# State-space core: the mask ahead of the state's update, and two convolution silus ahead of the first decays

## The chip, the cores and the metric

The kernel runs on one core of a Trainium2 chip. The metric is device microseconds of that core for one execution of the whole program; the time before is the median of three runs. Engines are named as the profile does: PE is TensorE, PEld its weight loads, DVE is VectorE, ACT is ScalarE, POOL is GpSimd, SP is SyncE, which issues the weight transfers.

## What is computed

The program runs a whole block: a recurrent and latent-attention layer, a state-space layer, then a second block with attention and a feed-forward part. The change lies in the state-space layer alone (1024 tokens, 4 groups of 8 heads with 64 columns each, 8 chunks of 128 tokens). Cut to what matters:

```
xbc = silu(causal_conv(x @ w_in[xbc], conv_w) + conv_b)      # per group: b, c and four x tiles
dt  = softplus(x @ w_in[dt] + dt_bias);  a_dt = dt * a_neg
xf  = x * dt
cs  = cumsum(a_dt) within each chunk of 128
decay[l, s] = exp(cs[l] - cs[s]) for s <= l, else 0
cb     = c @ b.T                                              # per chunk, 128 x 128
y_diag = (cb * decay) @ xf
states = b.T @ (xf * exp(cs[-1] - cs))
h_next = h * exp(cs[-1]) + states                             # carried from chunk to chunk
y_off  = (c @ h) * exp(cs)
y = y_diag + y_off + d_skip * x;  y = y * silu(z);  group norm;  y @ w_out
```

## The kernel before

The program is written per engine, and each engine's order is the order of its code; semaphores tie the engines together. Weights come in slabs of 128 x 1024 through a stage of two; GpSimd splits each into a high and a low part, and TensorE does three products for each weight tile (high by high, high by low, low by high), 24 pairs of 128x512 matmuls per slab, into PSUM banks in pairs that alternate. A pair of banks is free again when the engine that drains it has counted up `s_evac`.

**Ahead of the first core.** Slabs N_SSD to N_SSD+5 give the six tiles q = 0 to 5 of the first group (b, c, x0 to x3), N_SSD+6 the first z tile. VectorE's `conv_tile` (L2623, L2625) convolves a tile out of PSUM into CV[q % 2], a buffer of two, and so, from q = 2 on, first waits until ScalarE's `silu_conv` (L1867) of tile q - 2 is counted in `s_cs`. TensorE's product of slab n waits for the convolution of slab n - 2, which holds the same banks. Between the slabs TensorE also makes the sums of a_dt (L1230) and turns them (L1235). ScalarE takes their exponentials (L1873 to L1875), copies the turned sums (L1883), writes them to memory (L1885), reads two chunks' rows back to all partitions (`sum_rows`, L1880), and makes the first two chunks' decays (`decays`: eight Abs with a bias L1904, the rows of two chunks on L1880, one exponential L1909). Only then come the silus of q = 2 to 5, `silu_z` and the core.

**In a core.** `core` on TensorE, `core` on ScalarE and `group` on VectorE run steps that overlap three chunks. At step c TensorE makes cb and turns b and x of chunk c (L1134 to L1139), does a part of a z slab (L1117), then for chunk c - 1 the masked decays by xf (L1150, eight heads), c by state (L1152) and the new state's part (L1157, counted in `s_core`), then turns y rows of chunk c - 2 (L1165). Before L1150 it waits for `s_m`, which counts the masks, and for `s_b`, VectorE's chunk steps. VectorE at step c masks cb (L2708), scales x (L2711, L2713), waits for `s_core` of chunk c - 1, updates the state (L2718, L2719), adds the skip (L2665, four instructions), makes two row operations (`chunk_rows`, L2671, L2672) and multiplies decay by cb (`masked`, L2695) once the exponential is counted in `s_ex`. ScalarE at step c copies b's rows (L1928) and makes the decays of chunk c + 1; those of chunks 0 and 1 are made ahead of the core.

Of the kernel before, what the change touches and what calls it, by code (L numbers as in the profile page):

```python
# [10 lines left out]
ACT = mybir.ActivationFunctionType  # L11
AX = mybir.AxisListType

P = 128
# [11 lines left out]
CHUNKS = TOK // P  # L26
# [233 lines left out]
def program(nc, x_t, pos, w, vec, rows, consts, p_t, out):  # L260
    ctx = ExitStack()
    with ctx:
        base = [(nc.sbuf_base + 127) // 128 * 128]

        def place(at, name, shape, dt):
            n = int(np.prod(shape[1:])) * (2 if dt == BF16 else 4)
            t = nc.alloc_sbuf_tensor_at(name, shape, dt, offset=at)
            return t, at + (n + 127) // 128 * 128
# [5 lines left out]
        def sem(name):  # L274
            return ctx.enter_context(nc.semaphore(name))
# [32 lines left out]
        PS = ctx.enter_context(nc.psum_tensor("PS", [P, 8, HB], F32))  # L308
        pj_kept = nc.dram_tensor("pj_kept", (KT, P, TOK), F32, kind="Internal").ap()
        sums_kept = nc.dram_tensor("sums_kept", (CHUNKS * SSD_HEADS, P), F32, kind="Internal").ap()  # L310
# [5 lines left out]
        def flat(p):  # L316
            return pair(p).rearrange("p b t -> p (b t)")
# [42 lines left out]
        AV, at = place(at, "ssd_scratch", [P, HPG, P], F32)  # L360
# [48 lines left out]
        def head_square_at(k):  # L409
# [80 lines left out]
            c="centre_steps", cs="centre_sum", sq="squares", ss="square_sums", v="logarithm", rs="root",  # L490
# [88 lines left out]
        s_dta = sem("dt_steps_act")  # L579
        s_dtp = sem("dt_sums")  # L580
        s_cv = sem("ssd_conv_steps")
        s_cs = sem("ssd_conv_silus")
        s_av = sem("ssd_sums_stored_then_even_rows_loaded")
# [24 lines left out]
        def decay_place(c):  # L608
            return (2 - c) % 3
# [957 lines left out]
        def _(act):  # L1567
# [296 lines left out]
            def silu_conv(n, q, g):  # L1864
                act.wait_ge(s_evac[n % 2], (SSD_SLABS // 2) * g + n // 2 + 1)
                dst = BT[:, :] if q == 0 else CT[:, :] if q == 1 else XS[:, q - 2, :]
                nc.scalar.activation(dst, CV[:, q % 2, :], ACT.Silu).then_inc(s_cs, 1)  # L1867
# [9 lines left out]
            def sum_rows(n):  # L1877
                g, c = divmod(n, CHUNKS)
                rows = sums_kept[c * SSD_HEADS + g * HPG:c * SSD_HEADS + (g + 1) * HPG, :].rearrange("h l -> (h l)")
                act.dma_start(SR[:, n % 2, :, :].rearrange("p h l -> p (h l)"), rows.partition_broadcast(P)).then_inc(s_seg if n % 2 else s_av, 16)  # L1880

            act.wait_ge(s_dtp, 2)
            nc.scalar.activation(AV[:, 0:2, :].rearrange("p a b -> p (a b)"), PS[:, 7, 0:256], ACT.Copy).then_inc(s_dta, 1)  # L1883
            act.wait_ge(s_dta, 7)
            act.dma_start(sums_kept.rearrange("(q p) l -> p q l", p=P), AV[:, 0:2, :]).then_inc(s_av, 16)  # L1885
            act.wait_ge(s_av, 16)
            sum_rows(0)
            sum_rows(1)

            def decays(g, c):  # L1890
                n = CHUNKS * g + c
                if n % 2:
                    act.wait_ge(s_seg, 16 * (n // 2) + 16)
                else:
                    act.wait_ge(s_av, 16 * (n // 2) + 32)
                if c >= 3:
                    act.wait_ge(s_core, 8 * g + (c - 2))
                elif c == 2:
                    act.wait_ge(s_cs, 6 * g + 6)
                elif g:  # L1900
                    act.wait_ge(s_core, 8 * g)
                    act.wait_ge(s_gq, 3 * g)
                for h in range(HPG):
                    done = nc.scalar.activation(E[:, decay_place(c), h, :], SR[:, c % 2, h, :], ACT.Abs, scale=-1.0, bias=SUMS_A[:, c, g * HPG + h:g * HPG + h + 1])  # L1904
                done.then_inc(s_dtt, 1)
                act.wait_ge(s_dtt, n + 2)
                if n + 2 < CHUNKS * GROUPS:
                    sum_rows(n + 2)
                nc.scalar.activation(E[:, decay_place(c), :, :], E[:, decay_place(c), :, :], ACT.Exp, scale=-1.0).then_inc(s_ex, 1)  # L1909

            decays(0, 0)
            decays(0, 1)

            def silu_z(n, m, b, g):
                act.wait_ge(s_slab, SSD_SLABS * g + (n + 1))
                nc.scalar.activation(Z[:, m, :], flat(b), ACT.Silu).then_inc(s_evac[n % 2], 1)
# [75 lines left out]

            for q in range(2, 6):
                silu_conv(N_SSD + q, q, 0)
            silu_z(N_SSD + 6, 0, 0, 0)
            for g in range(GROUPS - 1):
                core(g)
# [121 lines left out]
            for m in range(4):  # L2119
                for step in range(SB_STEPS):  # L2120
                    if step < NU:
                        q0, T = SB_WIDE[step], NU * m + step
                        z, l = ZS[:, T % 3, :, q0:HB], SPF[:, T % 3, :, q0:HB]
# [16 lines left out]
                    if 1 <= step <= NU:  # L2140
                        q1, T1 = SB_WIDE[step - 1], NU * m + step - 1
                        a = ZS[:, T1 % 3, :, q1:HB]
# [97 lines left out]
            c = 4 * (FFN_BLOCKS - 1)  # L2240
# [57 lines left out]
        def _(dve):  # L2298
# [351 lines left out]
            def group(g, last=False):  # L2650

                def heads(x, c):

                    return x[:, c, bass.ds(g * HPG, HPG)].unsqueeze(2).to_broadcast([P, HPG, PDIM])

                def by_head(x):
                    return x.rearrange("p (h d) -> p h d", d=PDIM)

                def skip_and_turned(c, tiles=range(4)):
                    if c < 0:  # L2660
                        return
                    dve.wait_ge(s_yt, 8 * g + (c + 1))
                    for m in tiles:
                        x_c = XS[:, m, c * P:(c + 1) * P]
                        c_t(v.scalar_tensor_tensor(out=x_c, in0=x_c, scalar=VC[:, bass.ds(g * 4 + (VEC["ssd_d"] + m), 1)],  # L2665
                                                   in1=PS[:, turned_bank(c, last), m * P:(m + 1) * P], op0=ALU.mult, op1=ALU.add))
# [26 lines left out]
                def masked(c):  # L2693
                    dve.wait_ge(s_ex, 8 * g + (c + 1))
                    v.tensor_tensor(E[:, decay_place(c), :, :], E[:, decay_place(c), :, :], CB[:, :].unsqueeze(1).to_broadcast([P, HPG, P]),  # L2695
                                    ALU.mult).then_inc(s_m, 1)

                cv(v.memset(ST[:, :], 0.0)); cv.wait()
                for step in range(CHUNKS + 2):
                    c = step  # L2700
                    if c < CHUNKS:
                        if c == 0:
                            dve.wait_ge(s_cs, 6 * g + 6)
                        dve.wait_ge(s_cb, 8 * g + (c + 1))
                        dve.wait_ge(s_bk, 8 * g + (c + 1))
                        if c:
                            dve.wait_ge(s_m, 8 * g + c)
                        a_t(v.tensor_tensor(CB[:, :], PS[:, 4, 0:P], CN[:, C_UPTO, :], ALU.mult))  # L2708
                        if c >= 2:
                            dve.wait_ge(s_core, 8 * g + (c - 1))  # L2710
                        a_t(v.tensor_tensor(by_head(XF[:, c % 2, :]), by_head(PS[:, 5, :]), heads(DT, c), ALU.mult)); a_t.wait()  # L2711
                        if c + 1 < CHUNKS:
                            a_t(v.tensor_tensor(by_head(XFD[:, c % 2, :]), by_head(XF[:, c % 2, :]), heads(DS, c), ALU.mult)); a_t.wait()  # L2713
                    c = step - 1
                    if 0 <= c < CHUNKS:
                        dve.wait_ge(s_core, 8 * g + (c + 1))
                    if 0 <= c < CHUNKS - 1:
                        b_t(v.tensor_tensor(by_head(ST[:, :]), by_head(ST[:, :]), heads(DEC, c), ALU.mult)); b_t.wait()  # L2718
                        b_t(v.tensor_tensor(ST[:, :], ST[:, :], PS[:, 4, :], ALU.add)); b_t.wait()  # L2719
                    if step < CHUNKS - 1:  # L2720
                        skip_and_turned(step - 2)
                        chunk_rows(step - 1)
                    elif step <= CHUNKS:
                        dve.wait_ge(s_yt, 8 * g + (step - 1))
                        chunk_rows(step - 1)
                    if step < CHUNKS:
                        masked(step)
                    if last and step == CHUNKS:
                        half_lo(1, 0)
                        half_gate(2, 0)  # L2730
                    if last and step == CHUNKS + 1:
                        break
                    if step >= CHUNKS - 1:
                        skip_and_turned(step - 2)
                    if last and step == CHUNKS - 1:
                        half_gate(0, 0)
                        half_gate(1, 0)
                        half_lo(0, 0)
# [391 lines left out]
            b, c = FFN_BLOCKS - 1, 4 * (FFN_BLOCKS - 1)  # L3130
# [235 lines left out]
```

## Time and profile before

| | |
|---|---|
| median of 3 runs | 2706.81 us (2706.03 to 2709.93) |
| profiled execution | 2706.89 us |
| its span | 2705.1 us |
| TensorE busy | 2614.5 us, 97% |
| VectorE busy | 1643.3 us, 61% |
| GpSimd busy | 1146.6 us, 42% |
| ScalarE busy | 1022.9 us, 38% |
| share of the chain that ended last | TensorE 81%, VectorE 10%, ScalarE 5% |

The span is what the trace covers; the execution's time is about 1.8 us longer. An engine's busy share is over all stages. The state-space layer's part that the change touches lies between about 540 and 1300 us from the span's start: the tiles ahead of the first core up to 624, and the four cores at 624, 820, 1017 and 1213.

### The profile page before, as it was taken

Reading aid. Unit: us, or ns where it says so; the run is one execution under the profiler, and the core shown is the slowest. Engines: PE = TensorE matmul, PEld = TensorE weight load, DVE = VectorE, ACT = ScalarE, POOL = GpSimd, SP = SyncE. Lnnn points to the kernel's source line nnn. Section 1 sums busy time; section 2 is a strip of 40 time slices with the busy share of each in tenths; the row PEclk is TensorE's granted clock in tenths of the full one; section 3 lists DMA queues with packets and bytes.
Section 4 is the critical chain, followed back from the end, with each engine's and each line's share of the span. In section 5 each row is a group of like instructions: output and inputs, shape, how many; then the busy total and the mean of one; then the engine's idle time right before and its main releaser. Section 6 shows DMA issues by size and latency. Waiting matters only on the chain.

```text
span 2705.1 us, 32090 instructions
## 1 busy us (share of the span) xinstructions
PE 2614.5 (97%) x12240; PEld 2092.6 (77%) x12240; DVE 1643.3 (61%) x2024; ACT 1022.9 (38%) x1468; POOL 1146.6 (42%) x1422
## 2 busy tenths in 40 slices
PE   8999999989999999999999999999999999999998
PEld 7877878677787787887766777766888888888886
DVE  6636663756746746746877675675355556555556
ACT  2537871523404304304276666574211111111132
POOL 4633435431342432441442122224556666655653
PEclk9999999999999999999999999999999999999999
DMA  3110003121112112111230000002111111111312
GB/s 136 51 47 32 16 24 109 63 88 55 63 47 78 47 55 71 55 47 55 71 141 30 24 32 24 32 24 94 47 47 47 55 57 53 47 49 53 117 47 78
DMA packets 44817, 156.27 MB, mean 58 GB/s; under 512 B 4928, under 2 KB 5312, under 8 KB 44672
## 3 DMA queue, kind: packets, MB, share of 16 engines
q1 hardware_dynamic: 31392, 110.11, 12.3%
q10 hardware_dynamic: 13280, 44.17, 4.6%
q8 instruction: 98, 1.61, 0.2%
q14 instruction: 47, 0.39, 0.0%
HBM read 141.55 MB, written 12.71 MB: 57 GB/s over the span
## 4 chain that ended last, share of the span: by engine, by line
PE 81%; DVE 10%; ACT 5%; issue 3%; POOL 1%; ACTq 0%; DMA 0%; DVEq 0%; POOLq 0%
PE PS L787 36%; PE PS L1467 13%; PE PS L1493 10%; PE PS L1117 3%; PE PS L1150 2%; PE PS L1024 2%; PE PS L1515 2%; PE PS L923 1%; PE PS L1152 1%; PE PS L1378 1%; PE PS L1157 1%; PE PS L937 1%; PE PS L1339 1%; DVE sb_softplus L2983 1%; PE PS L1356 1%
## 5 line engine op out<-in xcount | busy, mean ns | idle before, releaser
L640 POOL CAST w_hi<-w_stage 128x1024 fp32r<-128x1024 f32 x130 | 145.5, 1119 | 1101.3 <-PE PS L787 770.8
L643 POOL TENSOR_TENSOR w_lo<-w_stage,w_hi 128x256 fp32r<-128x256 f32 x520 | 498.1, 989 | 10.4
L787 PE MATMUL PS<-XH,w_hi 128*128 128x512 f32 x1216 | 386.8, 399 | 16.6 <-DVE ssd_conv L2625 10.8
L787 PE MATMUL PS<-XL,w_hi 128*128 128x512 f32 x1216 | 377.5, 392 | 0.0
L787 PE MATMUL PS<-XH,w_lo 128*128 128x512 f32 x1216 | 376.4, 391 | 0.0
L787 PEld LDWEIGHTS PS<-XH,w_hi 128*128 128x128 f32 x1216 | 223.7, 189 | 70.2 <-issue 19.9
L787 PEld LDWEIGHTS PS<-XL,w_hi 128*128 128x128 f32 x1216 | 229.6, 189 | 49.3
L787 PEld LDWEIGHTS PS<-XH,w_lo 128*128 128x128 f32 x1216 | 229.5, 189 | 49.1
L714 POOL TENSOR_TENSOR w_lo<-w_stage,w_hi 128x256 fp32r<-128x256 f32 x260 | 220.7, 856 | 0.0
L710 POOL CAST w_hi<-w_stage 128x256 fp32r<-128x256 f32 x260 | 126.6, 490 | 185.6 <-PE PS L1467 108.2
L1467 PE MATMUL PS<-raw_hi,w_hi 128*128 128x512 f32 x512 | 158.0, 390 | 0.0
L1467 PE MATMUL PS<-raw_hi,w_lo 128*128 128x512 f32 x512 | 157.6, 389 | 0.0
L1467 PE MATMUL PS<-raw_lo,w_hi 128*128 128x512 f32 x512 | 157.6, 389 | 0.0
L1493 PE MATMUL PS<-ffn_u_hi,w_hi 128*128 128x512 f32 x392 | 152.5, 389 | 0.0
L1493 PE MATMUL PS<-ffn_u_lo,w_hi 128*128 128x512 f32 x392 | 152.5, 389 | 0.0
L1493 PE MATMUL PS<-ffn_u_hi,w_lo 128*128 128x512 f32 x392 | 152.5, 389 | 0.0
L3087 DVE TENSOR_TENSOR H<-H,PS 128x512 f32<-128x512 f32 x140 | 96.0, 685 | 77.0 <-PE PS L1493 77.0
L3028 DVE SCALAR_TENSOR_TENSOR ffn_t<-PS,root 128x1024 f32<-128x1024 f32 x32 | 39.2, 1225 | 154.3 <-PE PS L1467 145.1
L2205 ACT ACTIVATE ffn_t<-ffn_t 128x1024 f32<-128x1024 f32 x32 | 34.0, 1061 | 240.1 <-DVE ffn_t L3028 240.1
L1467 PEld LDWEIGHTS PS<-raw_hi,w_hi 128*128 128x128 f32 x512 | 96.1, 188 | 20.3 <-issue 0.5
L1467 PEld LDWEIGHTS PS<-raw_hi,w_lo 128*128 128x128 f32 x512 | 96.1, 188 | 19.9
L1467 PEld LDWEIGHTS PS<-raw_lo,w_hi 128*128 128x128 f32 x512 | 96.1, 188 | 19.9
(468 smaller groups left out, 5547.9 us busy)
## 6 DMA issues: line engine op xcount, KB each, us to landing
w_stage<-w SPq DMA_DIRECT2D x202, 512.0 KB, 3.3
ssd_sum_rows<-sums_kept ACTq DMA_DIRECT2D x32, 512.0 KB, 3.6
H<-x_t ACTq DMA_DIRECT2D x8, 512.0 KB, 8.2
pj_kept<-ple_proj_tiles ACTq DMA_DIRECT2D x8, 512.0 KB, 2.6
h_kept<-H ACTq DMA_DIRECT2D x8, 512.0 KB, 3.0
H<-h_kept ACTq DMA_DIRECT2D x4, 1024.0 KB, 4.9
out_t<-out_tiles SPq DMA_DIRECT2D x16, 256.0 KB, 2.1
x_again<-x_t ACTq DMA_DIRECT2D x12, 256.0 KB, 3.1
```

Of the source, the lines that this page charges most:

```text
L640: nc.gpsimd.tensor_copy(w_hi[:, slot, :, :], w_stage[:, slot, :, :]).then_inc(s_w_hi, 1)
L643: nc.gpsimd.tensor_tensor(w_lo[:, slot, k:k + 2, :], w_stage[:, slot, k:k + 2, :], w_hi[:, slot, k:k + 2, :].bitcast(F32), ALU.subtract).t ...
L710: nc.gpsimd.tensor_copy(ring(w_hi, e), src).then_inc(s_eh.sem, 1)
L714: nc.gpsimd.tensor_tensor(ring(w_lo, e), src, ring(w_hi, e).bitcast(F32), ALU.subtract).then_inc(done, count)
L787: mm = nc.tensor.matmul(outs[:, half, :], wt[:, slot, k, :], a[:, k - first, half * HB:(half + 1) * HB], start=(k == whole[0] and wt is w_ ...
L1024: mm = nc.tensor.matmul(PS[:, 2 * (n % 2) + half, :], wt[:, n % 2, k, :], a[:, k, half_cols(half)], start=(k == 0 and wt is w_hi and a is ...
L1117: mm = nc.tensor.matmul(PS[:, half, :], wt[:, n % 2, k, :], a[:, k, half * HB:(half + 1) * HB], start=(k == 0 and wt is w_hi and a is XH), ...
L1150: nc.tensor.matmul(PS[:, 2, 64 * h:64 * h + 64], E[:, decay_place(c), h, :], XF[:, c % 2, 64 * h:64 * h + 64], start=True, stop=True)
L1467: mm = nc.tensor.matmul(PS[:, 2 * (c % 2) + half, :], ring(wt, e + k // 2, k % 2), a[:, k, half * HB:(half + 1) * HB], start=(k == 0 and w ...
L1493: mm = nc.tensor.matmul(PS[:, BANK[j], :], ring(wt, e + i, k), a[:, ACTS_AT[j], k, :], start=(j not in BEFORE and k == 0 and wt is w_hi an ...
L1515: mm = nc.tensor.matmul(PS[:, 4 + 2 * e + half, :], ring(wt, e0 + k // 2, k % 2), a[:, t, half * HB:(half + 1) * HB], start=(first and wt ...
L3087: v.tensor_tensor(dst, dst, src, ALU.add).then_inc(s_dr, 1)
```

## The change

Two moves, no computation is changed. On VectorE the call `masked(c)` goes from behind the row operations of a step to behind the scaling of x, ahead of the wait for `s_core` and the state's update. On ScalarE the copy of the turned sums, their write and the first rows' reads go behind the silu of q = 3, and the two first decays behind the silu of q = 4; the silu of q = 5 follows them.

```
@@ ScalarE, ahead of the first core
             def sum_rows(n):
...
-            act.wait_ge(s_dtp, 2)
-            nc.scalar.activation(AV[:, 0:2, :].rearrange("p a b -> p (a b)"), PS[:, 7, 0:256], ACT.Copy).then_inc(s_dta, 1)
-            act.wait_ge(s_dta, 7)
-            act.dma_start(sums_kept.rearrange("(q p) l -> p q l", p=P), AV[:, 0:2, :]).then_inc(s_av, 16)
-            act.wait_ge(s_av, 16)
-            sum_rows(0)
-            sum_rows(1)
-
             def decays(g, c):
...
-            decays(0, 0)
-            decays(0, 1)
-
             def silu_z(n, m, b, g):
...
             for q in range(2, 6):
                 silu_conv(N_SSD + q, q, 0)
+                if q == 3:
+                    act.wait_ge(s_dtp, 2)
+                    nc.scalar.activation(AV[:, 0:2, :].rearrange("p a b -> p (a b)"), PS[:, 7, 0:256], ACT.Copy).then_inc(s_dta, 1)
+                    act.wait_ge(s_dta, 7)
+                    act.dma_start(sums_kept.rearrange("(q p) l -> p q l", p=P), AV[:, 0:2, :]).then_inc(s_av, 16)
+                    act.wait_ge(s_av, 16)
+                    sum_rows(0)
+                    sum_rows(1)
+                if q == 4:
+                    decays(0, 0)
+                    decays(0, 1)
             silu_z(N_SSD + 6, 0, 0, 0)
@@ VectorE, group()
                             a_t(v.tensor_tensor(by_head(XFD[:, c % 2, :]), by_head(XF[:, c % 2, :]), heads(DS, c), ALU.mult)); a_t.wait()
+                        masked(c)
                     c = step - 1
...
                         chunk_rows(step - 1)
-                    if step < CHUNKS:
-                        masked(step)
                     if last and step == CHUNKS:
```

ScalarE ahead of the first core, before: behind the dt copies (L1875) stand the copy of the turned sums, both decays, a table load, and then the four silus of x tiles (`ssd_x<-ssd_conv`).

```order
L1875 ACTIVATE ssd_dt<-PS 128x256
L1883 ACTIVATE ssd_scratch<-PS 128x256
L1885 DMA sums_kept<-ssd_scratch 128x2x128
L1880 DMA ssd_sum_rows<-sums_kept 128x1024 x2
L1904 ACTIVATE ssd_decay<-ssd_sum_rows,ssd_dt 128x128 x8
L1880 DMA ssd_sum_rows<-sums_kept 128x1024
L1909 ACTIVATE ssd_decay<-ssd_decay 128x1024
L1904 ACTIVATE ssd_decay<-ssd_sum_rows,ssd_dt 128x128 x8
L1880 DMA ssd_sum_rows<-sums_kept 128x1024
L1909 ACTIVATE ssd_decay<-ssd_decay 128x1024
L1867 ACT_TABLE_LOAD
L1867 ACTIVATE ssd_x<-ssd_conv 128x1024 x4
```

The same place in the changed kernel, up to the first table load behind the decays' start:

```order
L1875 ACTIVATE ssd_dt<-PS 128x256
L1867 ACT_TABLE_LOAD
L1867 ACTIVATE ssd_x<-ssd_conv 128x1024 x2
L1986 ACTIVATE ssd_scratch<-PS 128x256
L1988 DMA sums_kept<-ssd_scratch 128x2x128
L1880 DMA ssd_sum_rows<-sums_kept 128x1024 x2
L1867 ACTIVATE ssd_x<-ssd_conv 128x1024
L1896 ACTIVATE ssd_decay<-ssd_sum_rows,ssd_dt 128x128 x8
L1880 DMA ssd_sum_rows<-sums_kept 128x1024
L1901 ACT_TABLE_LOAD
L1901 ACTIVATE ssd_decay<-ssd_decay 128x1024
```

Two silus moved ahead of the sums' copy and one ahead of the first decay; behind these rows follow the second decay without a load, another table load and the last silu.

VectorE in a step of a core (here the third of the first group), before, from the masking of cb to the mask of the decays:

```order
L2708 TENSOR_TENSOR ssd_cb<-PS,CN 128x128
L2711 TENSOR_TENSOR ssd_xdt<-PS,ssd_dt 128x512
L2713 TENSOR_TENSOR ssd_xdt_decayed<-ssd_xdt,ssd_dt 128x512
L2718 TENSOR_TENSOR ssd_state<-ssd_state,ssd_dt 128x512
L2719 TENSOR_TENSOR ssd_state<-ssd_state,PS 128x512
L2665 SCALAR_TENSOR_TENSOR ssd_x<-ssd_x,VC,PS 128x128 x4
L2671 TENSOR_TENSOR ssd_y_rows<-PS,ssd_dt 128x512
L2672 TENSOR_TENSOR ssd_y_rows<-ssd_y_rows,PS 128x512
L2695 TENSOR_TENSOR ssd_decay<-ssd_decay,ssd_cb 128x1024
```

The same step in the changed kernel (the state's update has the lines 2719 and 2720 there):

```order
L2708 TENSOR_TENSOR ssd_cb<-PS,CN 128x128
L2711 TENSOR_TENSOR ssd_xdt<-PS,ssd_dt 128x512
L2713 TENSOR_TENSOR ssd_xdt_decayed<-ssd_xdt,ssd_dt 128x512
L2695 TENSOR_TENSOR ssd_decay<-ssd_decay,ssd_cb 128x1024
L2719 TENSOR_TENSOR ssd_state<-ssd_state,ssd_dt 128x512
L2720 TENSOR_TENSOR ssd_state<-ssd_state,PS 128x512
L2665 SCALAR_TENSOR_TENSOR ssd_x<-ssd_x,VC,PS 128x128 x4
L2671 TENSOR_TENSOR ssd_y_rows<-PS,ssd_dt 128x512
L2672 TENSOR_TENSOR ssd_y_rows<-ssd_y_rows,PS 128x512
```

The mask moved from the step's end to ahead of the state's update; TensorE's, GpSimd's and SyncE's orders stay as they are.

## Rows read from the trace of the kernel before

**Rows 1.** The page's first part: busy time, share of the span, instructions.
```profile
PE 2614.5 (97%) x12240; PEld 2092.6 (77%) x12240; DVE 1643.3 (61%) x2024; ACT 1022.9 (38%) x1468; POOL 1146.6 (42%) x1422
```

**Rows 2.** The chain that ended last, 560 to 660: start us, us, what.
```profile
589.96 0.24 PE PS L1235 x2
...
596.29 2.46 ACT ssd_decay L1904 x8
...
604.02 1.28 ACT L1867
605.32 1.07 ACT ssd_x L1867
```

**Rows 3.** Timeline of PE: start, us, engine, line, names, shapes, count [idle before].
```profile
590.49 0.62 PE L787 MATMUL PS<-XL,w_hi 128*128 128x512 f32 x2
...
600.49 0.61 PE L787 MATMUL PS<-XH,w_lo 128*128 128x512 f32 x2
611.92 1.19 PE L787 MATMUL PS<-XH,w_hi 128*128 128x512 f32 x2 [10.81 <-DVE ssd_conv L2625]
...
624.67 0.38 PE L1134 MATMUL PS<-ssd_c,ssd_b 128*128 128x128 f32 x2
```

**Rows 4.** Stretches: us, busy by engine, PEclk (granted clock), DMA share, GB/s.
```profile
612.00:616.00 4.00, 4.00 (x10) 3.15 (x11) 3.93 (x5) 0.86 (x1) 0.00 (x0) 0.55 0.00 0
616.00:624.70 8.70, 8.70 (x40) 7.16 (x39) 3.83 (x5) 1.06 (x1) 0.00 (x0) 1.00 0.00 0
```

**Rows 5.** Timeline of DVE ahead of the first core.
```profile
606.48 1.34 DVE L2623 TENSOR_SCALAR ssd_conv<-PS,VC 128x1024 f32<-128x1024 f32 x1 [22.18 <-ACT ssd_x L1867]
```

**Rows 6.** Waits, 540 to 1345: who waited, for whom, us in total, times, longest.
```profile
DVE ssd_state L2718 <- PE PS L1157: 67.6, 28, 3.0
...
PEld PS L1150 <- DVE ssd_decay L2695: 10.8, 16, 0.8
...
PE PS L1150 <- DVE ssd_decay L2695: 3.6, 12, 0.3
```

**Rows 7.** Timeline of ACT ahead of the first core.
```profile
581.19 0.39 ACT L1875 ACTIVATE ssd_dt<-PS 128x256 f32<-128x256 f32 x1
...
605.32 2.00 ACT L1867 ACTIVATE ssd_x<-ssd_conv 128x1024 f32<-128x1024 f32 x2
```

**Rows 8.** Line 2695: min/median/max ns, first and last start.
```profile
L2695 DVE TENSOR_TENSOR ssd_decay<-ssd_decay,ssd_cb x32: 1216/1218/1647, 628.0 to 1280.6; 128x1024 f32<-128x1024 f32 x32
```

**Rows 9.** Timeline of PE in the first core.
```profile
648.53 0.63 PE L1117 MATMUL PS<-XH,w_lo 128*128 128x512 f32 x2
...
650.72 1.08 PE L1152 MATMUL PS<-ssd_state,ssd_c 128*128 128x512 f32 x2
...
656.93 0.62 PE L1117 MATMUL PS<-XL,w_hi 128*128 128x512 f32 x2
...
659.68 1.08 PE L1152 MATMUL PS<-ssd_state,ssd_c 128*128 128x512 f32 x2
...
692.11 0.61 PE L1117 MATMUL PS<-XH,w_hi 128*128 128x512 f32 x2
...
694.62 1.08 PE L1152 MATMUL PS<-ssd_state,ssd_c 128*128 128x512 f32 x2
```

**Rows 10.** Timeline of DVE in the first core.
```profile
640.76 0.69 DVE L2713 TENSOR_TENSOR ssd_xdt_decayed<-ssd_xdt,ssd_dt 128x512 f32<-128x512 f32 x1
643.67 0.69 DVE L2718 TENSOR_TENSOR ssd_state<-ssd_state,ssd_dt 128x512 f32<-128x512 f32 x1 [2.22 <-PE PS L1157]
...
655.97 0.69 DVE L2672 TENSOR_TENSOR ssd_y_rows<-ssd_y_rows,PS 128x512 f32<-128x512 f32 x1
...
658.85 0.69 DVE L2713 TENSOR_TENSOR ssd_xdt_decayed<-ssd_xdt,ssd_dt 128x512 f32<-128x512 f32 x1
661.73 0.69 DVE L2718 TENSOR_TENSOR ssd_state<-ssd_state,ssd_dt 128x512 f32<-128x512 f32 x1 [2.19 <-PE PS L1157]
```

**Rows 11.** Timeline of ACT in the first core.
```profile
635.04 1.06 ACT L1909 ACTIVATE ssd_decay<-ssd_decay 128x1024 f32<-128x1024 f32 x1
```

## The prediction

> **What bounds the kernel now.** I read the page's busy shares first: TensorE is busy for 97% of the span [rows 1], so a change pays only where TensorE is seen to wait. Two places that the diff touches have such a wait.
>
> The first lies ahead of the state-space layer's first core. The chain of waits runs from TensorE at 589.96 through ScalarE's copy, the round trip of the sums and the two first decays to a table load at 604.02 [rows 2]. TensorE's own timeline beside it: its last product pair before the gap starts at 600.49, the next at 611.92 after 10.81 us of waiting for VectorE's convolution, and the slab that begins there ends with L1134 at 624.67 [rows 3]. Between 612 and 616 the granted clock is 0.55 (mostly the lower level, 1.2 GHz), after that 1.00 [rows 4]; the engine had idled just before. VectorE itself sat for 22.18 us, until 606.48, waiting for ScalarE's silu of an x tile [rows 5]: that tile's convolution writes a buffer of two, still held by the silu of tile q=2. That silu stands in ScalarE's program behind both decays.
>
> The second lies in all four cores. TensorE's chunk products L1150 wait for the masking L2695: 3.6 us over 12 waits on the matmul queue, the weight queue's row counts 16 such waits, four to a core, while VectorE waits 67.6 us over 28 times for L1157 before it updates the state [rows 6]. One wait is in the critical path while VectorE has idle time just ahead.
>
> **Part 1: silus ahead of the first decays.** Nothing is removed; two table loads are added, since the program now goes silu, exponential, silu. I rebuild the stretch from rows.
> - ScalarE finishes its last dt copy at 581.19 + 0.39 = 581.58 [rows 7]. VectorE has been idle since 606.48 - 22.18 = 584.30 [rows 5], so the convolutions of q=2 and q=3 are done by then. A load of 1.28 us [rows 2] and two silus of about 1 us each [rows 7] end before 586.5, while ScalarE would wait for TensorE's transposes at 589.96 [rows 2] anyway. Cost nothing; the cover is 3.5 us.
> - The convolution of q=4 then starts when its slab is done, at about 590.0, not at 606.48. From its start to TensorE's release it took 611.92 - 606.48 = 5.44 us [rows 3, 5], so it ends near 595.4. TensorE wants it at 600.49 + 0.45 = 600.94. The wait is gone with 5.5 us to spare.
> - TensorE's last slab of this stretch then runs at the pace of the one before: from 590.49 to 600.49 there are 22 pairs, 0.4545 us each [rows 3]. 24 pairs end at 600.94 + 10.91 = 611.85 instead of 624.67. That is **12.8 us**, of which 11.0 are the wait and 1.8 the slab at the lower clock.
> - What is late next? The core needs all six silus. ScalarE: silu q=4 from 595.4 to 596.5, by when the rows have landed (596.29); the two decays took 604.02 - 596.29 = 7.7 us [rows 2], now with one load of 1.28 inside, to 605.5; second load to 606.8; silu q=5 to 607.9. Its convolution needs 600.94 + 0.2 + 5.4 = 606.5. So the core is free to start 4 us before TensorE arrives at 611.85; both loads are hidden, and would cost one for one beyond these 4 us. The sums' write and the four row reads on ScalarE's queue keep their order among themselves and start on TensorE's transposes as before. SyncE's and GpSimd's orders don't change.
>
> In this trace a switch is one load of 1.28 us with the next activation right behind it, at 605.32 [rows 2]. The Trainium skill, "ScalarE: Activation LUTs", section "Table sets: the hidden batching unit", speaks against this edit: calls are to be batched by table set, and its section "What ACT_TABLE_LOAD costs" puts a switch at 2.66 us with a drain. By that price the two loads would take 2.8 us more and the 4 us would shrink to 1.2: the sum stays 12.8, and I would give the rival below that starts the core late 0.08 instead of 0.04. The row here shows no such drain, so I keep 1.28.
>
> **Part 2: masking ahead of the state's update.** No instruction is added; the mask, 1.22 us and at most 1.65 in 32 [rows 8], moves, in each of the 28 steps with an update, from the end of VectorE's step to before its wait for L1157's result. Queued behind the mask are now the state's two updates, the skips and the two row operations; TensorE's L1150 waits for the last of these too (semaphore of the chunk's steps), so the chain from L1157 to L1150 gets shorter by the mask and no more.
> - Gain on TensorE: without a wait, from the last L1117 pair to L1152 it takes 650.72 - 648.53 = 2.19 us; with it 659.68 - 656.93 = 2.75, and in the last step 694.62 - 692.11 = 2.51 [rows 9]. So 0.56 and 0.32 us a time. Three of the first kind and one of the second in each group (12 and 16 waits over four groups, [rows 6]): 3 x 0.56 + 0.32 = 2.0, times 4 = **8.0 us**. The other steps lose nothing to the mask, since TensorE is late there itself.
> - What is late next? The row operations ended at 655.97 + 0.69 = 656.66 [rows 10]; L1150 would start one pair's spacing, 0.45 us, after 656.93, at 657.38, and its weight load, by my estimate, half a pair sooner. So some 0.5 us of cover is left. This is the thin one.
> - Does the mask delay the update? The decayed copy L2713 ends at 658.85 + 0.69 = 659.54 and the update waits until 661.73, 2.19 us [rows 10]. The mask takes 1.22 to 1.65 [rows 8]. It fits either way, and the operations ahead of it come 1.2 us sooner as well.
> - Is its input there? The tightest is chunk 2 of the first group, whose exponential ends at 635.04 + 1.06 = 636.10 [rows 11] after a table load. The mask would now start behind L2713, which ended at 640.76 + 0.69 = 641.45 [rows 10] and comes up to 1.2 us sooner: 4 us to spare.
>
> Bounds for part 2: nothing at the low end (the rows replace the mask as the last to come), 8.0 at the high end plus perhaps 0.5 for steps with waits too small to separate. I take 8.0, because the cover of 0.5 us is counted from TensorE's own pace, which does not change when the wait goes.
>
> **Sum.** The profiled execution took 2706.89 us, span 2705.1; the median of three is 2706.81, so it is typical. 2706.9 - 12.8 - 8.0 = **2686.1 us**. Nothing later waits on a fixed time, so all that follows shifts along.
>
> **Rivals.**
> 1. Part 2 half: the rows' chain or a slowed mask eats the 0.5 us of cover in the steps without GpSimd's pause, giving about 4 us: 2690.1. Against it: the cover is positive in the rows. Chance 0.07.
> 2. Part 2 nothing: the mask pushes the state's update back by its own 1.22 us, and the chain is as long as before: 2694.1. It needs VectorE's idle 2.19 us to be gone. Chance 0.05.
> 3. Part 1 gives some back: the core starts late because ScalarE's chain of decays, loads and silu q=5 runs over its 4 us. Were the chain from silu q=4 to the end (596.5 to 607.9, 11.4 us) half as long again, it would lose 1.7 us: 2687.8; doubled, 7.4 us: 2693.5. Chance 0.04.
> 4. Slower: the exponential of a chunk comes so late that the mask holds VectorE's whole queue, state update included. Place: L2695 in the 24 steps whose exponential is made within the core. For chunk 2 it would have to slip from 636.10 past the update's release at 643.67 [rows 10], 7.5 us; each microsecond beyond costs up to 24 us in all. From 0.8 us beyond, that is 19 us, it outweighs part 1's 12.8 by over 0.2%; at 1 us, with part 2's gain gone, it gives 2706.9 - 12.8 + 24 = 2718.1. ScalarE's pace within a core speaks against it. Chance 0.02.
> 5. The change does not do what it says: the table loads or another holder of the convolution's buffer bring the wait back whole and the masks gain nothing: about 2706. Both orders are plain in the listing of instructions. Chance 0.02.
>
> **How the numbers follow.** The forecast has 0.80. The range of 2684.0 to 2691.0 takes in the forecast, rival 1 and the mild case of rival 3, with 0.6 us for part 2's upper bound and 1.5 for the scatter of the runs downwards; it leaves rivals 2, 4, 5 and the hard case of 3 out. 0.2% is 5.4 us, about what a measurement of this kernel can tell from no change; the forecast and rivals 1 to 3 are all faster by more: 0.96. Same 0.02, slower 0.02.
>
> **What would show it.** In the profile after, TensorE should have no wait of over 1 us between 560 and 612 us, the core's first L1134 should start near 611.9, and the granted clock should stay at 1.00 there; two more table loads stand on ScalarE, silu q=5 ending near 608. In the cores L1150 should no longer wait for L2695, nor for L2672; VectorE's wait before the state's first update should shrink to around 1 us, with the rest before L2708; a full core should be 2.0 us shorter. A new wait of TensorE for L2672, or a first L1134 after 613, would make the prediction wrong.

## The result and the profile after

| | before | after |
|---|---|---|
| median | 2707.7 us (2706.03 to 2709.93, 4 runs) | 2683.03 us (2681.41 to 2683.44, 4 runs) |
| profiled execution, its span | 2706.89 us, 2705.1 us | 2682.95 us, 2681.2 us |
| mean granted clock | 0.992 | 0.996 |

The ratio is 0.9907, with a 95% interval of 0.989 to 0.9924. The forecast was 2686.1 us with a range from 2684.0 to 2691.0: the sign and the mechanism came out as told, and the median lies 1.0 us under the range.

**Ahead of the first core.** Busy shares of after, to be set beside [rows 1], and then two stretches of it (columns as in [rows 4]):

```profile
PE 2605.0 (97%) x12240; PEld 2089.4 (78%) x12240; DVE 1651.6 (62%) x2024; ACT 1025.1 (38%) x1470; POOL 1145.7 (43%) x1422
...
600.00:612.00 12.00, 11.56 (x55) 9.54 (x54) 6.68 (x9) 5.65 (x9) 5.00 (x8) 1.00 0.26 89
612.00:616.00 4.00, 4.00 (x22) 3.43 (x22) 2.57 (x4) 0.93 (x4) 2.63 (x2) 1.00 0.10 12
```

ScalarE has the two added instructions (x1470). The granted clock is 1.00 where before had 0.55 [rows 4]. TensorE's timeline of after shows no wait for the convolution any more, only pairs 0.45 us apart up to the core:

```profile
586.53 0.62 PE L787 MATMUL PS<-XH,w_lo 128*128 128x512 f32 x2
...
608.56 0.62 PE L787 MATMUL PS<-XH,w_lo 128*128 128x512 f32 x2
609.02 0.38 PE L1134 MATMUL PS<-ssd_c,ssd_b 128*128 128x128 f32 x2
```

The wait of 10.81 us and the slab at the lower clock [rows 3] are gone. Why it could go stands in the timelines of ScalarE and VectorE of after:

```profile
578.79 1.28 ACT L1867 ACT_TABLE_LOAD   x1
580.09 2.01 ACT L1867 ACTIVATE ssd_x<-ssd_conv 128x1024 f32<-128x1024 f32 x2
587.40 0.39 ACT L1986 ACTIVATE ssd_scratch<-PS 128x256 f32<-128x256 f32 x1 [5.31 <-PE PS L1235]
...
592.52 1.06 ACT L1867 ACTIVATE ssd_x<-ssd_conv 128x1024 f32<-128x1024 f32 x1 [4.73 <-DVE ssd_conv L2625]
...
596.35 1.28 ACT L1901 ACT_TABLE_LOAD   x1 [0.39 <-ACT ssd_decay L1896]
...
602.53 1.28 ACT L1867 ACT_TABLE_LOAD   x1
603.83 1.06 ACT L1867 ACTIVATE ssd_x<-ssd_conv 128x1024 f32<-128x1024 f32 x1
```

```profile
587.19 1.34 DVE L2623 TENSOR_SCALAR ssd_conv<-PS,VC 128x1024 f32<-128x1024 f32 x1 [5.70 <-PE PS L787]
```

Two silus run before the sums are ready, and the copy L1986 still waits 5.31 us for TensorE, so they delay nothing. A third, of q=4, comes ahead of the first decay, so three silus stand ahead of it and not the two of the title. The convolution of q=4 now waits for TensorE and no longer for a silu [rows 5]. The last silu ends at 603.83 + 1.06 = 604.89, the core starts at 609.02: 4.1 us of cover, where 4 were worked out.

**In the cores.** Waits of after between 540 and 1330 us (who waited, for whom, us in total, times, longest); the list has no row in which L1150 waits for L2695 [rows 6], nor one for L2672:

```profile
DVE ssd_state L2719 <- PE PS L1157: 48.2, 28, 2.4
...
PE PS L1117 <- ACT ssd_z L1910: 3.5, 8, 0.4
...
PE PS L1117 <- ACT ssd_z L1905: 1.8, 4, 0.4
```

TensorE's and VectorE's timelines in the first core of after: from the last L1117 pair to L1152 it is now 643.42 - 641.23 = 2.19 us, the figure that [rows 9] have without a wait; the mask stands ahead of the state's update, which still waits 1.65 us.

```profile
641.23 0.62 PE L1117 MATMUL PS<-XL,w_hi 128*128 128x512 f32 x2
641.69 1.89 PE L1150 MATMUL PS<-ssd_xdt,ssd_decay 128*128 128x64 f32 x16
643.42 1.08 PE L1152 MATMUL PS<-ssd_state,ssd_c 128*128 128x512 f32 x2
```

```profile
625.05 1.22 DVE L2695 TENSOR_TENSOR ssd_decay<-ssd_decay,ssd_cb 128x1024 f32<-128x1024 f32 x1
627.92 0.69 DVE L2719 TENSOR_TENSOR ssd_state<-ssd_state,ssd_dt 128x512 f32<-128x512 f32 x1 [1.65 <-PE PS L1157]
```

**Where the 23.9 us went.** TensorE's timeline, cut at the first start of a line (a core runs from its first L1134 to its last L1165), in us, for three executions of each kernel:

| stretch | before: 1st | 2nd | 3rd | after: 1st | 2nd | 3rd |
|---|---|---|---|---|---|---|
| start to L1095 | 541.18 | 539.87 | 540.08 | 539.98 | 539.64 | 539.63 |
| L1095 to L1230 | 36.42 | 36.44 | 34.82 | 34.81 | 34.84 | 36.37 |
| L1235 to the first core | 34.87 | 34.73 | 35.24 | 22.03 | 22.01 | 22.01 |
| four cores together | 294.27 | 294.07 | 294.67 | 285.99 | 285.89 | 285.99 |
| L1339 to L1467 | 519.76 | 522.39 | 520.06 | 520.07 | 520.17 | 520.05 |

The first execution of each is the profiled one of the tables above. Between these two, the edited stretches give 34.87 - 22.03 = 12.8 us and 294.27 - 285.99 = 8.3 us. The other 2.8 us lie ahead of any edit in time: 1.2 up to L1095 and 1.6 from there to L1230.

### The profile page after: what moved, and what is told of

It is laid out like the page before. It is cut to its first block, busy times and chain, and to the rows that moved or that the text cites. A ratio compares the mean times of both kernels' runs of the same rounds, so it can differ in the third digit from the quotient of the medians.

```text
span 2681.2 us, 32092 instructions
## 1 busy us (share of the span) xinstructions
PE 2605.0 (97%) x12240; PEld 2089.4 (78%) x12240; DVE 1651.6 (62%) x2024; ACT 1025.1 (38%) x1470; POOL 1145.7 (43%) x1422
## 4 chain that ended last, share of the span: by engine, by line
PE 83%; DVE 9%; ACT 5%; issue 3%; POOL 1%; ACTq 0%; POOLq 0%; DVEq 0%
PE PS L787 35%; PE PS L1467 13%; PE PS L1493 10%; PE PS L1117 5%; PE PS L1024 2%; PE PS L1150 2%; PE PS L1515 2%; PE PS L923 1%; PE PS L1152 1%; PE PS L1157 1%; PE PS L1378 1%; PE PS L937 1%; PE PS L1339 1%; DVE sb_softplus L2982 1%; DVE mla_neg_max L2426 1%
## 5 line engine op out<-in xcount | busy, mean ns | idle before, releaser
L1467 PE MATMUL PS<-raw_hi,w_hi 128*128 128x512 f32 x512 | 158.0, 390 | 0.0
L1467 PE MATMUL PS<-raw_hi,w_lo 128*128 128x512 f32 x512 | 157.6, 389 | 0.0
L1467 PE MATMUL PS<-raw_lo,w_hi 128*128 128x512 f32 x512 | 157.6, 389 | 0.0
L1467 PEld LDWEIGHTS PS<-raw_hi,w_hi 128*128 128x128 f32 x512 | 96.1, 188 | 20.4 <-issue 0.5
L1467 PEld LDWEIGHTS PS<-raw_lo,w_hi 128*128 128x128 f32 x512 | 96.1, 188 | 20.0
L1467 PEld LDWEIGHTS PS<-raw_hi,w_lo 128*128 128x128 f32 x512 | 96.1, 188 | 20.0
```

What stands on the lines that cost most here:

```text
L1467: mm = nc.tensor.matmul(PS[:, 2 * (c % 2) + half, :], ring(wt, e + k // 2, k % 2), a[:, k, half * HB:(half + 1) * HB], start=(k == 0 and w ...
```

## The experiments

**One part at a time.** Two kernels were made: the changed one with VectorE's order of before, and the changed one with ScalarE's order of before.

```
part 1 alone (VectorE's group() as before)
-                        masked(c)
...
+                    if step < CHUNKS:
+                        masked(step)
```

> Part 1 alone: ScalarE's silus of q=2 to 4 ahead of the sums and decays, the mask left at the step's end. My theory (two separate gains, and what the changed kernel gained beyond them lies in stretches whose code did not change): 12.8 us less than before in the same comparison, TensorE's L1134 of the first core 12.8 us nearer to the end of the slab two before it, L1150 still waiting for L2695 as before, each core as long as before. Rival (the surplus belongs to part 1, for instance because ScalarE's new order changes the clock or the early stages): 14 to 17 us less, the surplus shown in this kernel's trace and not in that of part 2.

Measured: 2691.51 us (2689.99 to 2692.32), against 2706.69 for the kernel before in the same comparison; ratio 0.9941 (0.9927 to 0.9954). The stretch from L1235 to the core takes 22.01 us and the cores keep 73.5 us each, with the waits of [rows 6]:

```profile
PEld PS L1150 <- DVE ssd_decay L2695: 10.7, 16, 0.8
PE PS L1150 <- DVE ssd_decay L2695: 3.6, 12, 0.3
```

```
part 2 alone (ScalarE's order as before)
+            sum_rows(0)
+            sum_rows(1)
...
+            decays(0, 0)
+            decays(0, 1)
...
-                if q == 3:
...
-                if q == 4:
-                    decays(0, 0)
-                    decays(0, 1)
```

> Part 2 alone: the mask ahead of the state's update, ScalarE's order as before. My theory: 8.0 us less than before, 2.0 us in each of the four cores, no wait of L1150 left; the wait of 10.8 us ahead of the first core and the lower clock behind it stay. Rival (the surplus belongs to part 2): 10 to 12 us less.

Measured: 2696.76 us (2695.83 to 2699.2), ratio 0.9963 (0.9949 to 0.9976). Each core takes 71.5 us; the wait ahead of the first core is the old one, from the list of this kernel's waits:

```profile
PE PS L787 <- DVE ssd_conv L2625: 10.5, 1, 10.5
```

So the parts are independent: each makes its own wait vanish and leaves the other's. By medians they take 15.2 and 9.9 us off, each some 2 us more than its stretch of the table above. The 15.2 lie in the band of the first run's rival (14 to 17), and its sign was there too: from L1095 to L1230 the profile of part 1 alone takes 34.8 us, like after, and that of part 2 alone 36.4, like before. These two runs can't tell whether ScalarE's new order brings this part of the surplus; the last runs of this section show that it doesn't.

**The same kernels again.** Both were run unchanged beside them, to see how large a difference between two executions of one program can be.

> The kernel before, unchanged. Ratio 1.000. Theory of chance: the lower clock between 543 and 547 us and the 1.2 us of the stages ahead of it differ from one execution of the same program to the next; so a second trace of the same program may well show TensorE's clock at its upper level there, and reach L1095 up to 1 or 2 us sooner or later. Rival: both are fixed properties of this program, and the trace repeats the dip at 543 and the times ahead of it within 0.3 us.

Measured: 2706.34 us (2703.67 to 2709.71), ratio 0.9997 (0.9988 to 1.0006). The fall of the clock ahead of 548 us is there again, as the rival had it, but L1095 starts 1.3 us sooner, as the theory had it.

> The changed kernel, unchanged. About 24 us less than before. Theory of chance: the clock between 540 and 548 us may fall in this trace, and L1095 may start up to 1 or 2 us sooner or later than in the first trace. Rival: it repeats the first trace, without the fall and with L1095 at 539.98.

Measured: 2681.91 us (2681.2 to 2683.14), ratio 0.9907 (0.9891 to 0.9922). Again there is no fall, and L1095 starts 0.3 us sooner. The edited stretches of both kernels repeat within 0.2 us, as the table's second columns show.

**How thin the cover in the cores is.** In the changed kernel the first row operation L2671 is made twice in each step, which puts one more operation of 0.7 us between L1157 and L1150 (it counts on a semaphore of a later stage, whose wait there is raised by the 32 counts):

```
+                    again(v.tensor_tensor(by_head(YR[:, 0, :]), by_head(PS[:, 3, :]), heads(ECS, c), ALU.mult)); again.wait()
                     b_t(v.tensor_tensor(by_head(YR[:, 0, :]), ...
```

> The changed kernel, in which VectorE makes the first of its two row operations (L2671) twice in each step of a core: about 0.72 us more in the chain from L1157 to L1150. My theory (this chain is the next to come last; the trace of the changed kernel leaves 0.56 us between its end and the weight load of L1150 in the steps for chunks 3, 4 and 6, and over 1 us in the others): 0.15 to 0.3 us more in three steps of each core, a core 0.5 to 0.9 us longer than 71.5, waits of L1150 for L2672. Rival (VectorE idles 1.5 us and more in a step of 8.4, so 0.72 us is hidden): cores stay at 71.5 us.

Measured, in one execution: 2685.23 us, and cores of 72.1 us, 0.6 longer each. TensorE's timeline in the first core and two rows of the weight queue's waits (540 to 1330):

```profile
649.38 0.63 PE L1117 MATMUL PS<-XH,w_hi 128*128 128x512 f32 x2
649.91 1.97 PE L1150 MATMUL PS<-ssd_xdt,ssd_decay 128*128 128x64 f32 x16
651.72 1.08 PE L1152 MATMUL PS<-ssd_state,ssd_c 128*128 128x512 f32 x2
```

```profile
PEld PS L1150 <- issue: 3.7, 12, 0.3
...
PEld PS L1165 <- DVE ssd_y_rows L2674: 1.8, 4, 0.4
```

From the L1117 pair to L1152 it is 2.34 us instead of 2.19, three times a core; the weight queue's wait for L1150 is booked as "issue", 12 times, a row that after doesn't have. The rest of the 0.6 us lies at a core's end, where L1165 waits 0.4 us for the rows. The added operation pushed the chain back by 0.73 us (the spacing of two row operations on VectorE), of which 0.15 shows: the cover was 0.58 us. The estimate was 0.5. The expected waits of L1150 for the row operation are not named as such; that VectorE is behind the "issue" row is concluded from the one operation by which the two kernels differ.

The same line doubled in the kernel before, where no cover is left in the waiting steps:

> The kernel before, with the first row operation made twice in each step. My theory (there the rows and the mask are one chain to L1150 that is exposed in four steps of a core and within 0.1 us of it in the other three with a state's update): about 0.7 us more in seven steps, a core 4 to 5 us longer than 73.5. Rival (only the steps with a wait in the trace are exposed): 2.9 us longer. Rival (VectorE's idle time hides it): 73.5.

Measured, in one execution: 2734.66 us, cores of 80.2 to 81.9 us, 7 to 8 longer each, more than was expected. The waits of this kernel, and two stretches behind its first core's last steps:

```profile
PEld PS L1150 <- DVE ssd_decay L2697: 32.9, 28, 1.5
PE PS L1150 <- DVE ssd_decay L2697: 20.8, 28, 1.0
```

```profile
688.00:692.00 4.00, 4.00 (x19) 2.73 (x19) 0.75 (x2) 1.00 (x2) 0.00 (x0) 0.70 0.00 0
692.00:696.00 4.00, 4.00 (x17) 2.73 (x16) 2.54 (x4) 0.00 (x0) 0.00 (x0) 0.87 0.00 0
```

All 28 steps wait now, 12 more than in [rows 6]; on the weight queue's row that is 22.1 us more, 5.5 a core. The rest stands in the clock: 0.70 and 0.87 over two stretches of 4 us, some 1.7 us for the first core, behind a step in which TensorE waited 1.0 us for the mask; each of the other cores has a fall like it. One operation of 0.7 us thus costs 2.6 us over the four cores in the kernel after and 29.4 in the kernel before: what the mask's move bought is this cover as well. The first rival (2.9 us) counted only the steps that waited already; the theory (4 to 5 us) had the waits about right and left the clock out.

**How thick the cover ahead of the core is.** In the changed kernel seven more silus of one tile run behind the first two decays (again two waits of a later stage are raised by the added counts):

```
                 if q == 4:
                     decays(0, 0)
                     decays(0, 1)
+                    for j in range(7):
+                        nc.scalar.activation(XS[:, 2, :], CV[:, 0, :], ACT.Silu).then_inc(s_g7, 1)
+                        act.wait_ge(s_g7, j + 1)
```

> The changed kernel, in which ScalarE makes the silu of q=4 seven more times behind the first two decays, about 7.6 us ahead of the silu of q=5, each waiting for the one ahead. My theory (the core's start has a cover of 4.1 us on ScalarE): the stretch from L1235 to the first L1134 is about 3.5 us longer than 22.0, and up to 2 us more if the clock falls behind that wait. Rival (the core does not hang on ScalarE's chain, something else has held it): unchanged 22.0.

Measured, in one execution: 2688.9 us. ScalarE's and TensorE's timelines and a stretch:

```profile
604.05 7.61 ACT L1996 ACTIVATE ssd_x<-ssd_conv 128x1024 f32<-128x1024 f32 x7
611.69 1.06 ACT L1867 ACTIVATE ssd_x<-ssd_conv 128x1024 f32<-128x1024 f32 x1
```

```profile
612.89 0.57 PE L1134 MATMUL PS<-ssd_c,ssd_b 128*128 128x128 f32 x2 [3.44 <-ACT ssd_x L1867]
```

```profile
612.00:616.00 4.00, 3.11 (x11) 2.79 (x12) 0.99 (x3) 1.94 (x3) 1.42 (x3) 0.64 0.34 104
```

7.64 us of added work moved the core back by 3.6 (25.63 instead of 22.03 from L1235), so some 4.0 us were covered, as the prediction had it. The first core then took 72.6 us instead of 71.5: the granted clock was 0.64 behind the idle time.

**What became late next.** In the chain that ended last of after, the cores show one thing besides TensorE itself, three times each: the instruction of ScalarE that drains a z slab, a silu (L1905) the first time and a copy (L1910) twice.

```profile
630.66 1.03 ACT ssd_z L1910
631.69 0.14 issue
631.83 1.63 PE PS L1117 x6
```

The same place in TensorE's timeline:

```profile
630.79 0.60 PE L1139 MATMUL PS<-CN,ssd_x 128*128 128x128 f32 x4
631.83 0.70 PE L1117 MATMUL PS<-XH,w_hi 128*128 128x512 f32 x2 [0.44 <-ACT ssd_z L1910]
```

From L1139 to the next L1117 it takes 631.83 - 630.79 = 1.04 us there, against 0.36 in steps without it: 0.68 a time. So a version was made in which the z slabs of a core alternate between two pairs of banks; TensorE's wait for the last z slab behind each core but the last goes with it:

```
+        def z_pair(i, last):
+            return 3 if i == 0 or (i == 2 and not last) else 0
...
-                    mm = nc.tensor.matmul(PS[:, half, :], ...
+                    mm = nc.tensor.matmul(PS[:, bank + half, :], ...
...
-                pe.wait_ge(s_evac[(N_CORE + 2) % 2], (SSD_SLABS // 2) * g + (N_CORE + 2) // 2 + 1)
...
-                nc.scalar.activation(Z[:, m, :], flat(0), ACT.Copy)...
+                nc.scalar.activation(Z[:, m, :], flat(z_pair(m - 1, last)), ACT.Copy)...
```

> The changed kernel, in which the z slabs of a core go to two pairs of PSUM banks in turn (0 and 3), so that TensorE's L1117 does not wait for ScalarE's copy of the z tile before; in the last group the third slab still does. It tells what comes last in a core once the mask is out of the way. My theory (TensorE's own work): 0.68 us less at each of three waits in a core and 0.92 at its end, 10 us less than the changed kernel in all, near 2672. Rival (with these pauses gone VectorE's rows, with 0.56 us of cover, come last in every step): half of it, near 2677, with waits of L1150 for L2672.

Measured: 2676.08 us (2673.36 to 2676.59), ratio to the kernel before 0.9887 (0.9871 to 0.9904). The cores took 69.5, 69.5, 69.5 and 70.2 us and the gaps between them 121.9 instead of 122.8, together the 10 us expected; the medians of separate comparisons differ by 6 to 7, which is nearer to the rival's 2677 than to the theory's 2672, although no L1150 waits for a row operation in its list. So it was run once more, with the changed kernel beside it.

> The changed kernel with z slabs alternating between two bank pairs within a core, once more, timed beside the changed kernel. By the ledger of its own stretches it takes 10 us off (2.0 in three cores, 1.3 in the last, 0.9 in three of the gaps between cores); by medians of separate comparisons it took 6 us off. Theory that its first profile had a bad execution (granted clock low at 542 to 546, 1426, 1450 and 2664 to 2676): 2671 to 2673 us this time, in the better rounds. Rival, that the denser cores bring the clock down later in each execution and give some 4 us back: 2675 to 2677 again, with the same low stretches after 1400 us.

Measured: 2674.56 us (2672.34 to 2674.76), ratio 0.9883 (0.9866 to 0.9899); the changed kernel in the same comparison took 2684.23, so the difference is 9.7 us. Cut like the table above, the two profiles differ by 7.4 in the cores and 0.92 in each of three gaps, 10.2. The median lies between the two bands that were expected (2671 to 2673 and 2675 to 2677). The low stretches at 1426 and 1450 us of its first profile did not come back, and the second profile of before has such falls too, at 1457 and 1481 us, so the rival that denser cores bring the clock down later falls. Of the z waits in the cores one is left in its list:

```profile
PE PS L1121 <- ACT ssd_z L1913: 0.4, 1, 0.4
```

This version is faster than both kernels.

**The 2.8 us that nobody edited.** What remained was why the profiles of before and after differ ahead of 548 us, where both run the same instructions on TensorE. Two more profiles were taken.

> The kernel before, unchanged, a third profile. Open is why the kernel after came out some 3 us under the forecast, ahead of 548 us, in stretches whose code nobody touched: from the first L1095 (the turning of the dt rows) to the first L1230 (their sums) the trace of before shows 36.4 us and that of the changed kernel 34.8, with the granted clock at about half in part of 543 to 548 in the one and not in the other. Theory: it is a chance of the execution, since the kernel before with its row operation made twice shows 34.8 and the version with alternating z banks, which has the new ScalarE order, shows 36.4. Then this execution may show either 34.8 or 36.4, and the sum of all the other stretches outside the two that were edited agrees with the first trace within some 3 us. Rival: ScalarE's old order sets the fall: 36.4 again. Time by both 2703 to 2710 us; each core 73.5 us, L1235 to the first core 34.7.

> The changed kernel, unchanged, a third profile, timed in the same comparison as the version with alternating z banks. Theory (chance of the execution): 2681 to 2684 us, with 34.8 or 36.4 us from the first L1095 to the first L1230; the two edited terms as in the first profile, 22.0 us from L1235 to the first core and 71.5 us a core. Rival (the new ScalarE order removes the fall of the clock): 34.8 once more.

Measured: the kernel before 2705.49 us in the one run, the kernel after 2684.23 us (2684.06 to 2686.91), ratio to the kernel before in the same comparison 0.9924 (0.9907 to 0.9941). The stretch 544 to 548 of four profiles, in this order: before and after as first profiled, before and after of the third profiles:

```profile
544.00:548.00 4.00, 4.00 (x12) 3.12 (x11) 3.89 (x4) 1.88 (x4) 2.96 (x5) 0.58 0.41 131
```
```profile
544.00:548.00 4.00, 4.00 (x19) 3.34 (x18) 3.89 (x4) 0.73 (x1) 1.85 (x3) 1.00 0.43 136
```
```profile
544.00:548.00 4.00, 4.00 (x20) 3.30 (x19) 3.89 (x4) 0.83 (x1) 1.96 (x3) 1.00 0.37 137
```
```profile
544.00:548.00 4.00, 4.00 (x15) 3.18 (x15) 3.89 (x5) 0.38 (x1) 1.45 (x3) 0.77 0.41 155
```

The fall has changed sides. In the table the third execution of before lacks its 1.6 us (34.82) and the third of after has it (36.37). Over all profiles of this study it stands in two of three of the kernel before, in one of three of the kernel after, in the version with part 2 alone and in both of the z version; it is absent with part 1 alone, with the doubled row in either kernel, and with the seven silus. ScalarE's new order neither makes nor removes it: the rival falls.

The 1.2 us ahead of L1095 have no single place. Some 0.5 of them come between 205 and 222 us, where the clock stays low longer in the first profile of before than in that of after:

```profile
212.00:216.00 4.00, 4.00 (x12) 2.65 (x11) 1.73 (x3) 2.45 (x5) 1.75 (x3) 0.50 0.25 78
```
```profile
212.00:216.00 4.00, 3.84 (x15) 2.87 (x14) 2.38 (x3) 2.78 (x5) 1.53 (x3) 0.80 0.33 89
```

The second and third profiles of before reach L1095 1.3 and 1.1 us sooner than its first, so this too belongs to the execution.

## Why the prediction was off

- **What bounds the kernel, and where.** Right: the two waits it named were the two that paid, and each alone gave its own part.
- **Part 1, 12.8 us.** Measured 12.8 in the first pair of profiles and 12.7 to 13.2 between any two of the table. All four covers held: the early silus ended 5.3 us before the copy of the sums could start, the convolution of q=4 ended in time, the loads cost nothing, and the core could start 4.1 us ahead of TensorE. It was forecast to start near 611.9 and started at 609.02; 2.8 of that are the shift ahead of the edit.
- **The price of a switch.** The prediction set 1.28 us for a load against the 2.66 with a drain that the Trainium skill ("ScalarE: Activation LUTs", "What ACT_TABLE_LOAD costs") states. The trace agrees with a load of 1.28 us and shows no drain: the loads at 578.79 and 602.53 start 0.02 us behind the activation ahead of them, and the next one starts 0.02 behind their end. The Trainium skill's rule to batch calls by table set (the same page, "Table sets: the hidden batching unit") spoke against this edit; here two more switches cost no time, since they lie under the 4 us.
- **Part 2, 8.0 us.** Measured 8.3. Neither rival 1 nor 2: the state's update still waits 1.5 to 1.65 us for L1157 (2.4 for a core's last), and no L1150 waits for L2672. About 1 us was forecast, the idle 2.19 less the mask's 1.22: that was a misreading, since VectorE's work in a step stays the same, and in the steps that got shorter its idle time shrinks only by the 0.56 us by which the step does. The thin cover of 0.5 us was there, 0.58 by the doubled row.
- **Rivals 3 to 5.** Rival 3 needed ScalarE's chain to run over its 4 us, which took seven more silus. Of 4 there is no sign: VectorE waited for no exponential ahead of L2695. The change does what it says.
- **The sum and the range: the step that failed.** The step is the term of the sum for everything that was not edited: "2706.9, so it is typical", with 1.5 us for the scatter downwards (the further 0.6 for part 2's upper bound is 0.5 where the prediction works it out). The two edits were sized to 0.3 us together, and the result still lay 3.1 us lower, because the unedited stretches, some 2376 of the 2705 us, were taken over from one execution of before. In it the clock had fallen at 544 to 548, which cost 1.6 us, and it reached L1095 1.2 us later than after's did. That execution's time agreed with the median of three, and this said little: over all comparisons single executions of the kernel before took between 2702.84 and 2709.93 us, of after between 2681.2 and 2686.91. The fastest of before lies 4 us under the 2706.8 that the sum started from, so 1.5 was too little. Some of the miss is luck: of the three medians of after, 2683.03, 2681.91 and 2684.23, the last lies in the range.

What stays open: whether the unedited stretches are a little shorter in the kernel after on the average. By medians after is 22.4 to 24.8 us faster in the three comparisons, by means 21.0 to 25.1; the edited stretches account for 21.1. Up to L1230 the three executions of before average 576.3 us and those of after 575.1, with 1.5 to 2.7 us between executions of one kernel; three each can't tell 1.2 us from chance. Outside the edited stretches and the program's last 14 us the granted clock is at its lower level for 20.4, 20.4 and 17.0 us in the three profiles of before, and for 13.6 us in each of after. In the other profiles with ScalarE's new order it is 10.2 to 23.8 us, so the order alone does not set it; what does was not found.

## What to carry over

A buffer of two ties its producer to whoever empties it: when an engine waits for a slot, look at what its holder is queued behind, and move the releasing instruction ahead of whatever doesn't need to come first, even at the price of a table load, if the end of that queue has cover. An operation whose inputs are early belongs into its engine's idle time ahead of a wait, not behind it on the path of the one who waits. When the edits are worth less than 1%, check the stretches that the edit can't touch: two profiles of one program tell how far they scatter, and that goes into the range.

## What the runs showed of the hardware

The granted clock can fall to the lower level with TensorE busy, and not at the same place in each execution of one program. From 541.18 in the first profile of before TensorE makes 16 products of 32 x 32 and then goes straight to full pairs, and yet three pairs stand 0.85 us from the next instead of 0.45, and one on either side 0.6 to 0.7:

```profile
541.18 1.97 PE L1095 MATMUL PS<-CN,ssd_decay 32*128 32x32 f32 x16
543.22 0.73 PE L787 MATMUL PS<-XH,w_hi 128*128 128x512 f32 x2
543.79 0.91 PE L787 MATMUL PS<-XL,w_hi 128*128 128x512 f32 x2
544.49 1.05 PE L787 MATMUL PS<-XH,w_lo 128*128 128x512 f32 x2
545.35 1.05 PE L787 MATMUL PS<-XH,w_hi 128*128 128x512 f32 x2
546.20 1.05 PE L787 MATMUL PS<-XL,w_hi 128*128 128x512 f32 x2
547.05 0.78 PE L787 MATMUL PS<-XH,w_lo 128*128 128x512 f32 x2
547.67 0.62 PE L787 MATMUL PS<-XH,w_hi 128*128 128x512 f32 x2
```

That cost 1.6 us each time it was seen, and nothing when it was not. Two falls in the second profile of before, at 1457 and 1481 us and behind idle times of 1.5 and 1.6 us, lengthened its stretch from L1339 to L1467 to 522.39 us. Second, a wait can cost more than its length: in the run with the seven silus the clock was 0.64 behind 3.44 us of idle time, and the first core took another 1.1 us.
